# First expert's rows by one-hot products of the residual rows, in place of a gather and transposes

## The edit

For expert 0 the gather from `XS` and the eight transposes go. VectorE makes `FIRST[t]`, for each of the five tiles: a matrix of the tile's rows by 96 places, that holds the row's `rs` (one over its root mean square) where the row's place in expert 0's list is that column, and zero elsewhere. For it, `x0` (the choice of expert 0 times `rs`) is made once the experts are chosen, and `FIRST` from `PLACE` and `x0` at the end of `rank`. TensorE then multiplies each of the eight chunks of `H[t]` with `FIRST[t]` and adds up over the tiles in PSUM banks 0 and 1, which thus hold what the transposes left there. The products of tiles 0 to 2 stand in TensorE's order ahead of the rank sums of the late tiles, those of tiles 3 and 4 between these sums and the row numbers. `IDX` is still made for the other 15 experts, and expert 1's gather becomes the first on GpSimd.

```diff
--- before.py
+++ after.py
@@ -375,6 +375,7 @@
         XU = [BIAS[:, D * j:D * j + D].rearrange("p (k n) -> p k n", k=KC) for j in range(2)]
         UR = [KQ4[:, :], V4[:, :]]
         PLACE = K8[:, 0:2, :].rearrange("p a n -> p (a n)")[:, 0:2 * NT * P].rearrange("p (x n) -> p x n", n=P)
+        FIRST = K8[:, 3, 0:NT * CAP].rearrange("p (t n) -> p t n", n=CAP)
         UPPER1 = V8[:, 4, :]
         PICKED = K8[:, 2, 0:NT * CAP].rearrange("p (t n) -> p t n", n=CAP)
         YL = KQ4[0:CAP, :]
@@ -386,7 +387,7 @@
                         ("m1", NT), ("m2", NT), ("e1", NT * NE), ("oh1", NT * NE), ("oh2", NT * NE), ("A", (NT + 1) * NE),
                         ("RK", 2 * NT), ("EC", 2 * NT), ("hid", 2 * NT * NE),
                         ("ed", NT), ("den", NT), ("rden", NT), ("SL", 2 * NT), ("SS", 2 * NT), ("Sm", 2 * NT),
-                        ("tot", NE), ("ix", NE), ("nm", 1), ("np", PASSES - 1), ("nf", 1), ("d", NT)):
+                        ("tot", NE), ("ix", NE), ("nm", 1), ("np", PASSES - 1), ("nf", 1), ("d", NT), ("x0", 2 * NT)):
             rt[name] = Vf[:, at:at + n]
             at += n
         assert at <= 8 * D - 4 * P
@@ -865,7 +866,6 @@
                                                     in_offset=bass.IndirectOffsetOnAxis(ap=SLi[0:r, ch, t:t + 1], axis=0))\
                                 .then_inc(sem(f"yg_in_{t}"), 16)
 
-                gather(0, 0)
                 gather(1, 1)
 
                 with pool.Fori(2, NE - 1, 2) as e:
@@ -1053,8 +1053,21 @@
                                        start=(x == 0), stop=(x == NT + EARLY - 1))
                 mm.then_inc(sem("ranks"), 1)
 
+            def first_rows(l, t):
+
+                if t in (0, EARLY):
+                    pe.wait_ge(sem("first_ready"), (1 if t == 0 else 2) + l * 2)
+                r = ROWS[t]
+                for k in range(KC):
+                    mm = pe.matmul(PS[:, k // 4, (k % 4) * P:(k % 4) * P + CAP], H[0:r, t, :].rearrange("p (n k) -> p k n", k=KC)[:, k, :],
+                                   FIRST[0:r, t, :], start=(t == 0 and k % 4 == 0), stop=(t == NT - 1), skip_group_check=True)
+                if t == NT - 1:
+                    mm.then_inc(sem("xt_tr"), 1)
+
             def places(l):
 
+                for t in range(EARLY):
+                    first_rows(l, t)
                 pe.wait_ge(sem("routed"), 3 + l * 6)
                 pe.wait_ge(sem("ix_ready"), 1 + l)
                 lo, n = EARLY * NE, (NT + 1) * NE
@@ -1064,6 +1077,8 @@
                     mm = pe.matmul(PS[:, 7, first:n], c("ones"), rt["A"][:, first - d * NE:n - d * NE], start=False,
                                    stop=True, skip_group_check=True)
                 mm.then_inc(sem("ranks"), 1)
+                for t in range(EARLY, NT):
+                    first_rows(l, t)
 
                 pe.wait_ge(sem("routed"), 4 + l * 6)
                 late = [ch * NT + t for ch in range(2) for t in range(EARLY, NT)]
@@ -1076,8 +1091,7 @@
             def moe(l):
                 def x_tr(e, j):
 
-                    k = 8 * e + 16 - 8 * j
-                    pe.wait_ge(sem(f"xg_in_{j}"), k + l * (8 * NE))
+                    pe.wait_ge(sem(f"xg_in_{j}"), 8 * e + 8 * j + l * (8 * NE - 16 + 16 * j))
                     after(pe, sem("xt_ready"), e + l * NE)
                     transposes(XG[j], 0, CAP, KC).then_inc(sem("xt_tr"), 1)
 
@@ -1169,7 +1183,6 @@
                             mm = pe.matmul(PS[0:CAP, 5 + n, :], HT96[:, f, :], w[:, f, 512 * n:512 * n + 512], start=(f == 0), stop=(f == FC - 1))
                     mm.then_inc(sem("down_done"), 1)
 
-                x_tr(0, 0)
                 expert(0, 0)
                 picked_tr()
                 expert(1, 1)
@@ -2133,6 +2146,10 @@
                 dve.tensor_tensor(u("oh1", NE), u("oh1", NE), val, ALU.mult)
                 then(dve.tensor_tensor(u("oh2", NE), u("oh2", NE), val, ALU.mult))
                 dve.tensor_tensor(flat("A", NE), flat("oh1", NE), flat("oh2", NE), ALU.add).then_inc(sem("routed"), 1)
+                for ch, oh in enumerate(("oh1", "oh2")):
+                    for t0, t1, r in ((lo, min(hi, NT - 1), P), (NT - 1, hi, ROWS[NT - 1])):
+                        if t0 < t1:
+                            dve.tensor_tensor(v("x0", None, ch * NT + t0, ch * NT + t1)[0:r], v(oh, NE, t0, t1)[0:r, :, 0], rs[0:r, t0:t1], ALU.mult)
 
                 rid = c("rid")[:, lo:hi].rearrange("p (t a) -> p t a", a=1).to_broadcast([P, m, NE])
                 for ch, oh in enumerate(("oh1", "oh2")):
@@ -2157,6 +2174,16 @@
                     ins = dve.tensor_tensor(PLACE[:, a:a + n, :], c("place").rearrange("p (a n) -> p a n", a=1).to_broadcast([P, n, P]),
                                             rt["RK"][:, a:a + n].rearrange("p (x a) -> p x a", a=1).to_broadcast([P, n, P]), ALU.is_equal)
                 ins.then_inc(sem("routed"), 1)
+                dve.wait_ge(sem("routed"), (2 if lo == 0 else 4) + l * 6)
+                for t in range(lo, hi):
+                    r = ROWS[t]
+                    ins = dve.tensor_scalar(FIRST[0:r, t, :], PLACE[0:r, t, 0:CAP], rt["x0"][0:r, t:t + 1], None, ALU.mult)
+                then(ins)
+                for t in range(lo, hi):
+                    r = ROWS[t]
+                    ins = dve.scalar_tensor_tensor(out=FIRST[0:r, t, :], in0=PLACE[0:r, NT + t, 0:CAP], scalar=rt["x0"][0:r, NT + t:NT + t + 1],
+                                                   in1=FIRST[0:r, t, :], op0=ALU.mult, op1=ALU.add)
+                ins.then_inc(sem("first_ready"), 1)
 
             def rows_picked(l):
```

## The program it belongs to

```python
def rms_norm(x, g):
    return x * rsqrt(mean(x * x, axis=-1) + EPS) * g

def hier_moe(x, norm_g, w_rg, w_re, w_gate, w_up, w_down):
    u = rms_norm(x, norm_g)
    lg = einsum('ntd,dg->ntg', u, w_rg)
    p_top, g_sel = top_k(softmax(lg), 1)
    le_all = einsum('ntd,gde->ntge', u, w_re)
    le = take_along_axis(le_all, g_sel[..., None], axis=2)[:, :, 0, :]
    top_v, top_i = top_k(le, 2)
    gate = p_top * softmax(top_v)
    expert_id = g_sel * EXPERTS_PER_GROUP + top_i
    dense_w = sum(one_hot(expert_id, N_EXPERTS) * gate[..., None], axis=-2)
    h = silu(einsum('ntd,edf->ntef', u, w_gate)) * einsum('ntd,edf->ntef', u, w_up)
    h = h * dense_w[..., None]
    return einsum('ntef,efd->ntd', h, w_down)
...
h = h + hier_moe(h, ffn_norm_g[layer], ...)
```

## Where the time went without the edit

| | us |
|---|---|
| time, median of 3 runs | 1424.8 |
| lowest, highest run | 1419.22, 1425.31 |
| profiled execution: span | 1423.9 |
| TensorE matmul busy (PE) | 1308.9, 92% |
| TensorE weight load busy (PEld) | 1003.8, 70% |
| VectorE busy (DVE) | 539.0, 38% |
| ScalarE busy (ACT) | 297.5, 21% |
| GpSimd busy (POOL) | 167.7, 12% |

### Profiler output for the unedited kernel

The page is one execution under the profiler, slowest core; times in us unless marked ns, Lnnn a source line. Parts: engine busy times, 40 slices in busy tenths (PEclk is TensorE's granted clock), DMA queues, the critical chain, the costliest instruction groups (busy, mean ns, idle before and its releaser), DMA issues.

```text
span 1423.9 us, 36482 instructions
## 1 busy us (share of the span) xinstructions
PE 1308.9 (92%) x15444; PEld 1003.8 (70%) x15444; DVE 539.0 (38%) x1276; ACT 297.5 (21%) x715; POOL 167.7 (12%) x202
## 2 busy tenths in 40 slices
PE   6969999999897999999989999999997799999996
PEld 5858999998544766666755665555445799999983
DVE  3631000000275547564756766664026200000005
ACT  2200111111231132313234443434111011111110
POOL 3100000010202111121211112110000100000002
PEclk9869999999987999999989989999997799999998
DMA  8949999999998799998978796975263599999986
GB/s 283 366 140 367 383 383 387 391 384 360 329 358 275 234 303 357 301 360 299 356 241 298 264 343 233 340 261 181 78 261 141 178 371 383 390 391 390 393 318 207
DMA packets 147223, 437.02 MB, mean 307 GB/s; under 512 B 20711, under 2 KB 51304, under 8 KB 138270
## 3 DMA queue, kind: packets, MB, share of 16 engines
q1 hardware_dynamic: 99494, 367.57, 69.9%
q10 hardware_dynamic: 37296, 38.09, 8.2%
q0 software_dynamic: 10320, 29.79, 6.6%
HBM read 406.31 MB, written 29.44 MB: 306 GB/s over the span
## 4 chain that ended last, share of the span: by engine, by line
PE 65%; issue 13%; DVE 8%; DMA 6%; SPq 4%; ACT 3%; ACTq 1%; POOL 0%; DVEq 0%; POOLq 0%
PE PS L1090 12%; PE PS L1094 12%; PE PS L1343 8%; PE PS L1122 6%; PE PS L1127 5%; PE PS L1477 5%; PE PS L1015 3%; DMA W<-in_cache_v 3%; PE PS L1383 2%; PE PS L1421 2%; SPq L675 2%; PE PS L1429 2%; PE PS L1441 2%; DMA KV<-in_cache_k 1%; PE PS L1105 1%
## 5 line engine op out<-in xcount | busy, mean ns | idle before, releaser
L1094 PE MATMUL PS<-W,KV 128*32 128x128 f32 x3072 | 345.3, 275 | 0.0
L1090 PE MATMUL PS<-W,KV 128*32 128x384 f32 x3072 | 342.0, 491 | 3.2 <-DVE KV L2033 3.2
L1094 PEld LDWEIGHTS PS<-W,KV 128*32 128x32 f32 x3072 | 337.5, 111 | 2.2
L2263 DVE TENSOR_TENSOR KV<-KV,PS 128x384 f32<-128x384 f32 x32 | 17.7, 554 | 482.6 <-PE PS L1108 426.7
L1343 PE MATMUL PS<-W 128*128 128x256 f32 x768 | 178.3, 386 | 0.7 <-ACT KV L1750 0.7
L1343 PEld LDWEIGHTS PS<-W 128*128 128x128 f32 x768 | 144.3, 193 | 30.2 <-issue 7.9
L1122 PE MATMUL PS<-W,KV 128*32 128x384 f32 x1440 | 162.2, 488 | 0.0
L1127 PE MATMUL PS<-W,KV 128*32 128x256 f32 x960 | 162.2, 327 | 0.0
L2402 DVE STREAM_TRANSPOSE KV<-KV 128x1024 f32<-128x1024 f32 x128 | 154.9, 1226 | 8.0 <-DMA KV<-in_cache_k 8.0
L1090 PEld LDWEIGHTS PS<-W,KV 128*32 128x32 f32 x3072 | 150.7, 110 | 4.5 <-DVE KV L2033 4.1
L1127 PEld LDWEIGHTS PS<-W,KV 128*32 128x32 f32 x960 | 95.6, 109 | 14.4
(11 more groups left out here) (304 smaller groups left out, 1507.2 us busy)
## 6 DMA issues: line engine op xcount, KB each, us to landing
W<-in_w_gate SPq DMA_DIRECT2D x32, 2048.0 KB, 16.6
W<-in_w_up SPq DMA_DIRECT2D x32, 2048.0 KB, 17.0
W<-in_w_down SPq DMA_DIRECT2D x32, 2048.0 KB
KV<-in_cache_k SPq DMA_DIRECT2D x256, 256.0 KB, 5.4
W<-in_cache_v SPq DMA_DIRECT2D x128, 512.0 KB, 8.0
yd<-KV ACTq DMA_DIRECT2D x30, 288.0 KB, 8.4
W<-in_w_kvf SPq DMA_DIRECT2D x4, 2048.0 KB, 17.4
W<-in_w_kvf ACTq DMA_DIRECT2D x8, 1024.0 KB, 8.4
```

Source lines behind the costliest of these rows:

```text
L1090: pe.matmul(PS[32 * q:32 * q + 32, bank, 0:WIDE], x, w[:, k, 0:WIDE], start=(k == 0), stop=(k == KC - 1), tile_position=(0, 32 * q), skip_ ...
L1094: mm = pe.matmul(PS[CAP:P, bank, P * q:P * q + P], x, w[:, k, WIDE:FF], start=(k == 0 and q == 0), stop=(k == KC - 1), tile_position=(0, C ...
```

## On the chip

The kernel now needs 1.2% more time.

The changed kernel takes 1438.8 us, median of 4 runs (1437.63 to 1443.03), against 1425.05 us for the kernel before (4 runs, 1419.22 to 1426.61). The ratio is 1.0116, 95% interval 1.008 to 1.0151: slower by 13.7 us. The profiled execution has a span of 1435.4 us against 1423.9 us.

What follows compares the result with a forecast made beforehand. Expert 0's products were taken to wait on one serial chain, in each layer. Removing 13 us and adding 80 records summed to about -6 or +6 us by the clock; a value between gave 1423 us, range 1414 to 1433.

Steps and rivals of the forecast that it cites:

- the path: Ahead of expert 0: one serial chain through TensorE, VectorE, GpSimd and a DMA; every microsecond passes to the end, once per layer.
- if the clock rises some 5 us into them they take about 8 us: Early products in TensorE's 5.3 us of waiting: with that rise, about 8 us, pushing the rank sums back 2 to 3 us.
- 1.3 us was booked as a gain: Late tiles' rank sums behind the early products: they win 1.3 us back by the high clock.
- the first gate product was to save 1 to 3 us a layer: Gate product after the new products: warmed up by them, it would save 1 to 3 us a layer.
- -6 us, if the high level held: Sum for both layers: about -6 us if the high clock holds through the late products.
- +6 us, if it fell ahead of the late products: Sum for both layers: about +6 us if the clock falls in the 2.5 us gap ahead of the late products.
- the case named as the strongest on the other side: Clock stays low through all 80 records: 18 us a layer against the 5.3 us gap and 6.5 us removed, giving 1439 us.
- 0.12 us for a record with a whole weight load at the high level: Price of TensorE records with whole weight loads: 0.12 us at the high clock, 0.23 us at the low one.
- 3.8 to 7.4: Late products, tiles 3 and 4, 32 records a layer: 3.8 to 7.4 us, all on the chain.
- The fall in VectorE's gap that the prediction feared: Ahead of the late products: the clock may fall in the 2.5 us gap, making the sum about +6 us.
- The gather, its issue and the transposes: Taken out of the chain ahead of expert 0: 0.8 + 4.1 + 1.6 = 6.5 us per layer, 13 us in all.
- VectorE's early `FIRST`: Layer 0, ahead of the last router product: about 1.4 us, by 0.19 us an operation.

## Afterwards

### Why the prediction was wrong

The prediction was no change that counts, 1423 us in a range of 1414 to 1433 us; the kernel took 1438.8 us, 1.2% more than before and 6 us above that range. It had the path right: what TensorE can't hide in its wait, and what stands behind the rank sums, passes to the end. It had the cost of the new products wrong, because it let the clock rise under them.

**Main cause.** The new products put 19.8 us of TensorE work into each layer's serial stretch ahead of expert 0: 80 float32 records of 0.24 to 0.26 us at the 1.2 GHz level. 5.3 us of it fit into a wait of TensorE. They replace a gather and transposes that were worth 6.75 us in layer 0 and 7.6 us in layer 1. Taking products away shows it. Without those of the two late tiles the stretch was 8.0 us shorter in each layer and the kernel took 1426.7 us; without those of the three early tiles it was 6.0 us shorter and the kernel took 1427.2 us. The kernel before took 1424.9 us beside these.

**The step that failed: "if the clock rises some 5 us into them they take about 8 us".** The 48 records of the three early tiles took 11.57 us, with the granted clock at 0.50 from end to end, though TensorE had no gap for 18.6 us. So they pushed the rank sums behind them back by 6.1 us, where the prediction had 2 to 3 us, and those sums won nothing: 2.28 us for ten records as before, where 1.3 us was booked as a gain. Another gain was hung on the same rise: warmed up by the new products, the first gate product was to save 1 to 3 us a layer. It began at the low level in both layers; up to the first weight load behind it, layer 0 lost 0.25 us and layer 1 won 1.5, as the level happened to rise sooner there after the product's start.

**The middle between two cases was not the likeliest case.** The prediction set -6 us, if the high level held, against +6 us, if it fell ahead of the late products, and took a value between. What happened was the case named as the strongest on the other side, the low level under all 80 records, for which it gave 1439 us. That this is the measured time to 0.2 us is partly luck: it priced the products at 18 us where they took 19.8, left VectorE's late work at 1 us a layer out, and had 6.5 us a layer for the gather. The trace of the kernel before bore on the choice. The row number products of the early tiles, 12 records with loads of 128 columns, took 2.74 us there (0.23 us each) in both layers, and in layer 1 the clock was 0.50 from 1090 to 1094 us, under these and the 1.90 us of router products straight ahead of them. The new products resemble them, with 96 columns in place of 16. They should have been priced at 0.23 us first, and the high level held against that as the exception.

**A row misread.** The prediction took 0.12 us for a record with a whole weight load at the high level from the rows it names. The row there with 0.12 us (16 router records in 1.90 us) has loads of 64 columns, at a clock of 0.52. The figure holds by another row of the kernel before, with loads of 128 columns at a clock of 1.00:

```profile
64.24 1.96 PE L1031 MATMUL PS<-wr,BIAS 128*128 128x20 f32 x16
```

```profile
64.20:66.10 1.90, 1.90 (x18) 1.86 (x17) 1.56 (x5) 0.20 (x1) 0.00 (x0) 1.00 0.63 204
```

**The late products cost 8.1 us, not 3.8 to 7.4.** A record took 0.26 us there, a little above the 0.23 us read from the row, and none ran at the high level. The fall in VectorE's gap that the prediction feared does occur: with the one-hot matrix `FIRST` as the weights and the residual rows streamed in 512 columns, the level was 1.00 at 78 to 82 us and fell to 0.50 at 84.2 us, while TensorE waited 2.7 us for VectorE. In the changed kernel there was no high level to lose.

**What was right.** The gather, its issue and the transposes gave 6.5 us by the forecast, 6.75 and 7.6 us by the traces. VectorE's early `FIRST` delayed layer 0 by 1.5 us (forecast 1.4, though its six operations at the forecast's 0.19 us are only 1.2), the late one added 0.9 us in each layer (forecast 1). With VectorE's new work alone, and the gather put back, the kernel took 1427.6 us, 1.0033 of the kernel before (1.0012 to 1.0053), and the trace shows 1.5 us of delay from it, so that work is a small part. That the delay passes to the end also held in kind: layer 0's first weight load came 9.35 us later on the trace, and its last expert 9.3 us later.

**Why they are so slow.** With 32 columns in place of 96 the early records took the same 11.57 us, so at the low level the columns that stream don't set their pace. The columns of the weight load do: at the low level 16 router records with loads of 64 columns took 1.89 us, 0.12 us each, and records with loads of 128 columns 0.23 to 0.24 us. "TensorE: Matmul & The Clock Gate" of the Trainium skill, section "LDWEIGHTS (loading the stationary operand)", says that a load's time goes with the columns of the stationary operand. The trace agrees with that. By its formula, 128 columns take some 107 ns, an estimate. On the figure the measurement decides: such float32 records came every 0.12 us at the high level and every 0.23 to 0.24 us at the low one.

**What stays open.** The stages account for 17.5 us in the two layers, of which about 1.5 us comes back in layer 1's first gate product. The medians differ by 13.7 us (the interval spans 11 to 22 us), and the two profiled executions by 11.5 us. Of that gap the profiles explain 4.0 us: the stretch between the stages, which the change hardly touches, was that much shorter in the profile of the changed kernel, and over the eight kernels profiled here it varied from 990.8 to 1005.4 us. Outside it the changed kernel's profile is 15.5 us longer. What makes that stretch vary isn't shown. Nor is it shown why the level stayed low under the new products beyond the contrast with the runs in which it rose, and the changed kernel was not tried with all its products at the high level.

### What to carry to other kernels

When matmuls replace a DMA on a serial path, price each by the nearest row with the same weight load at the clock level which that very stretch shows, and take a higher level only if a row shows it under work of the same shape. An idle gap hides only what fits in it: 11.6 us put into 5.3 us of waiting delayed everything behind it by the rest. Where the float32 operand with many columns can be the one that streams, the same sum takes fewer weight loads: 20 records in place of 80 gave a stage some 5.5 us shorter in each layer here, even with a copy and eight transposes more. That took the loss away and won nothing: 1427.0 us, against 1424.9 us with the gather.

### What the runs showed of the hardware

TensorE worked without a gap from 70 us to 88.6 us and stayed at the 1.2 GHz level, with float32 records of 16 to 96 columns, nearly all on weight loads of 128 columns. With 256 columns on the same loads the level was 2.4 GHz some 4 us after they began in layer 0 and some 3 us after in layer 1, and 48 records with 2.7 times the columns took 13.5 and 12.9 us in place of 11.6. In that run TensorE then waited 2.7 us ahead of the late records of 96 columns. In layer 0 these began at the high level, and it fell 0.4 us after their start (0.50 from 93 us on); in layer 1 it had fallen within the wait. So unbroken work alone did not bring the high level in this case.
